# A hybrid decoder layer on one core: three low parts per group and two sums of weights made by adding transfers

## The chip, the cores and the metric

The kernel runs on one core of a Trainium2 chip. Its time is the device time of one launch in microseconds, the median of several runs. The core has a matrix engine (TensorE, PE in the profile, with its weight loads as PEld), VectorE (DVE), ScalarE (ACT), GpSimd (POOL) and SyncE (SP), which only issues transfers. Each engine works through its own list of instructions in order, and they meet at semaphores. All transfers run on the same 16 DMA engines; SyncE and GpSimd each have a queue to them.

## The reference

One layer over 1024 tokens of width 1024, all in float32, then a final RMSNorm:

```python
h = rmsnorm(x, norm_g[layer])
proj = h @ w_in[layer]
b_a, c_a, x_a, z_a, q, k, v, z_b, g_a, g_b = jnp.split(proj, split_points, axis=-1)
y_a = short_conv_branch(b_a, c_a, x_a, z_a, conv_w[layer], conv_b[layer], w_a_out[layer])
y_b = retention_branch(q, k, v, z_b, w_b_out[layer])
merged = jax.nn.sigmoid(g_a) * y_a + jax.nn.sigmoid(g_b) * y_b
x = x + merged @ w_o[layer]
```

`w_in` is 1024 by 12288. The convolution branch gates, filters over three positions and projects; the retention branch rotates q and k, runs a chunked recurrence in four heads, normalises, gates and projects.

## The kernel before, in words

**Stages.** First the values (two groups of Strassen products with the tokens as rows), then `h @ w_in` for all other columns in 20 groups (`GROUPS`), then retention, then the three output products. The change lies in the 20 groups.

**A group** makes 512 columns of the projection for all 1024 tokens: groups 0 and 1, and 18 and 19, are the merge gates, 2 to 9 the convolution branch, 10 to 17 q, k and z. It is one Strassen-Winograd step: the four quadrants of the group's weights (a, b, c, d, each 128 x 1024 floats, 512 KB) give four sums, S1 = b + d, S2 = S1 - a, S3 = a - b, S4 = c - S2, and seven products in the order 1, 6, 2, 5, 7, 3, 4 (`ORDER`). In groups 1 to 18 (`TWICE`) product 4 is a Strassen step of its own and takes two short units of quarters (`second_units`). So a group has eight units there, numbered on through all groups by `unit_at`; `place_of` and `columns_of` go back from a unit's number.

**A unit.** float32 weights are multiplied as a high part, rounded to the matrix engine's format, and a low part, which is the rest. ScalarE's `high` (L1088) copies the weights to the high half of a slot. VectorE's `low` (L1583) subtracts that from the weights and writes the low half. PE (L2486, L2488, L2489; the quarters L2430 to L2432) does three matmuls a tile: high by high, high by low, low by high, 24 in a unit. There are three slots (`SLOTS`), so the slot of unit u is free when unit u-3 has ended: the parts of unit u can be made while units u-2 and u-1 run.

```python
            nc.vector.tensor_tensor(slot[:, 1, :], src, slot[:, 0, :].bitcast(F32), ALU.subtract).then_inc(w_ready, 1)
```

**Buffers of weights.** Five buffers of 512 KB (`work`) change roles from group to group (`ROLES`). SyncE loads the next group's quadrant (L563) as soon as the low part of the last product that reads the buffer is made, in the order a, d, b, c; after these loads it issues the stores of the group before (gate stores, convolution output L610, q and k L584 to L636), again in program order.

**Sums.** GpSimd makes the four sums, `s1` (L878), `s3` (L883), `s2` (L889) and `s4` (L896), and the four quarter sums of the second step (`second_sums`, L903 to L908). In a conv group's successor it also multiplies three gates (`conv_gate`, L922, L926, L929), in that of a q/k/z group and in the group itself two sigmoid products each (`silu`, L914). The order in a group is written out by hand: gates or sigmoid products of the group before, second sums, S1, S3, S2 of the next group, then S4 of the next group.

**Results.** ScalarE keeps product 1 (`first`, L1187) and the first block (`c11`); VectorE adds the others from PSUM (`add`, L1729; `second_rest`, L1748). PE waits for these before it writes a bank again. ScalarE's and VectorE's lists are written by unit: in the turn of unit u they first make the parts of unit u+2.

Of the kernel before, what the change touches and what calls it, by code (L numbers as in the profile page):

```python
# [53 lines left out]
TILE_ORDER = [(0, 0), (0, 1), (0, 2), (0, 3), (1, 2), (1, 3), (1, 0), (1, 1)]  # L54
QUARTER = HALF // 2
SLOTS = 3
WARM_UP = 15
# [56 lines left out]


def place_of(u):

    return UNIT_TABLE[u - VALUE_UNITS] if u < UNITS else (GROUPS, u - UNITS)


def summed_until(g):

    return 16 + 4 * g + 4 * len([n for n in TWICE if n < g])


def second_summed(g, n):

    return summed_until(g) + 4 + n

# [142 lines left out]
def build(nc, x_t, columns, w_value, w_channel, w_last, x_rows, final_g, rope, tables, identity, out):  # L272
# [50 lines left out]
    def raw(name, area, low):  # L323
# [47 lines left out]
    work_in = [sem(f"work_in{n}") for n in range(5)]  # L371
    summed = sem("summed")
    w_hi, w_ready, unit_done = sem("w_hi"), sem("w_ready"), sem("unit_done")
# [4 lines left out]
    z_sig, z_made, conv_step, y_made, y_out = (sem(n) for n in ("z_sig", "z_made", "conv_step", "y_made", "y_out"))  # L378
    rope_in, turn_step, turn_hi, turn_lo, turn_out = (
        sem(n) for n in ("rope_in", "turn_step", "turn_hi", "turn_lo", "turn_out"))  # L380
    silu_sig_made, silu_made = sem("silu_sig_made"), sem("silu_made")
# [7 lines left out]
    qk_in, v_raw_in = ([sem(f"{n}{b}") for b in range(AHEAD)] for n in ("qk_in", "v_raw_in"))  # L389
    table_in, beside_q = sem("table_in"), sem("beside_q")  # L390
    score_full, rows_full, update_full, o_full = (sem(n) for n in ("score_full", "rows_full", "update_full", "o_full"))
# [22 lines left out]
    last_kept, last_sum, tile_done = (sem(n) for n in ("last_kept", "last_sum", "tile_done"))  # L414
    row_ready, row_out = sem("row_ready"), sem("row_out")

# [76 lines left out]
    def _(sp):  # L493
# [118 lines left out]
        def turn_stores(g):  # L612
# [17 lines left out]
            for n, half in enumerate((1, 0)):  # L630
                one, two = (tp_first, tp_v2) if half else (tp_c11, tp_v)
                sp.wait_ge(turn_lo, 4 * i + 2 * n + 2)
# [8 lines left out]
        for part in range(2):  # L641
            sp.dma_start(kept_d[:, part], t4_part(1, part).bitcast(F32)).then_inc(x_in[4], 16)
        for g in range(GROUPS):
            if g + 1 < GROUPS:
                sp.wait_ge(w_ready, unit_at(g, 2) + 1)
                sp.wait_ge(summed, summed_until(g) + 4)
                load_work(g + 1, "a", 0)
# [4 lines left out]
            if g + 1 < GROUPS:  # L652
                sp.wait_ge(w_ready, unit_at(g, 5) + 1)
                load_work(g + 1, "d", 3)
                sp.wait_ge(w_ready, unit_at(g, 7) + 1)
                load_work(g + 1, "b", 2)
                sp.wait_ge(w_ready, unit_at(g, 3) + 1)
                load_work(g + 1, "c", 1)
# [179 lines left out]
        for t in range(TT):  # L838
# [4 lines left out]
                .then_inc(row_out, 16)  # L843
        sp.wait_ge(row_out, 16 * TT)

    @block.gpsimd
    def _(pool):
# [25 lines left out]
        def s1(g):  # L873
            a, b, c, d, e = buffers(g)
            work_loaded(g, "b")
            work_loaded(g, "d")
            pool.wait_ge(w_ready, ended_at(g - 1) + 1 if g else unit_of(1, 3, 1) + 1)
            nc.gpsimd.tensor_tensor(e, b, d, ALU.add).then_inc(summed, 1)  # L878

        def s3(g):  # L880
            a, b, c, d, e = buffers(g)
            work_loaded(g, "a")
            nc.gpsimd.tensor_tensor(b, a, b, ALU.subtract).then_inc(summed, 1)  # L883

# [87 lines left out]

# [22 lines left out]

        pool.wait_ge(table_in, 16)
        v_low(0)
# [63 lines left out]
    def _(act):  # L1061
        def high(u):
# [14 lines left out]
            else:  # L1077
# [312 lines left out]
        def retention_begins(s):  # L1390

            act.wait_ge(table_in, 16)
            act.wait_ge(unit_done, unit_at(GROUPS - 1, 2) + 1)
# [178 lines left out]
    def _(dve):  # L1572
        def low(u):
            dve.wait_ge(w_hi, u + 1)
            if u < VALUE_UNITS:
# [140 lines left out]
        def add(g, product):  # L1716
# [11 lines left out]
            dst, src = {6: (v, one), 5: (v2, one), 7: (v2, v2), 3: (one, one), 4: (v, v)}[product]  # L1728
            nc.vector.tensor_tensor(dst, at, src, ALU.add).then_inc(sum_made, 1)  # L1729

        def second_first(g):

            dve.wait_ge(unit_done, unit_at(g, 4) + 1)
            at = tp_v[g % 2][:, 0, 0:QUARTER]
            nc.vector.tensor_tensor(at, psum[:, second_bank(g), 0:QUARTER], at, ALU.add).then_inc(value_sum, 1)

        def second_rest(g):
# [4 lines left out]
            for n, (quarters, bank, c) in enumerate(((slice(1, 4), z, 0), (slice(1, 4, 2), z + 1, 0),  # L1742
# [4 lines left out]
                product = psum[:, bank:bank + 1, c:c + QUARTER].broadcast_to([P, 2 if n else 3, QUARTER])  # L1747
                nc.vector.tensor_tensor(at, product, at, ALU.add).then_inc(value_sum, 1)  # L1748

# [60 lines left out]
        def turn(g, n, step):  # L1810
# [7 lines left out]
            if step == 0:  # L1818
                after(g, 4 if n else 3)
                dve.wait_ge(rope_in, 16)  # L1820
                if n:
# [20 lines left out]
        def turned(g, n):  # L1842
            i, m = g - QZS.start, g % 2
            one, two = (a[m][:, 0, :] for a in ((tp_c11, tp_v) if n else (tp_first, tp_v2)))
            dve.wait_ge(turn_hi, 4 * i + 2 * n + 1)
            nc.vector.tensor_tensor(one.bitcast(F32R), one, two, ALU.subtract).then_inc(turn_lo, 1)
            dve.wait_ge(turn_hi, 4 * i + 2 * n + 2)
            nc.vector.tensor_tensor(turn_a[n][:, :].bitcast(F32R), turn_a[n][:, :], turn_b[n][:, :], ALU.subtract)\
                .then_inc(turn_lo, 1)

        def score_decayed(s):
            h = s % HEADS
            dve.wait_ge(score_full, s + 1)
            dve.wait_ge(table_in, 16)
            if s >= 2:
# [509 lines left out]
    def _(pe):  # L2365
# [19 lines left out]
        def value_unit(u):  # L2385
# [31 lines left out]
            last.then_inc(unit_done, 1)  # L2417

        def second_units(g):

# [19 lines left out]

            pe.wait_ge(w_ready, u + 1)
            pe.wait_ge(sum_made, 5 * g + sums_until(ORDER, 7))
# [4 lines left out]
            product_of_quarters(u, 2, second("T4"), c21).then_inc(unit_done, 1)  # L2447
            pe.wait_ge(w_ready, u + 2)
            product_of_quarters(u + 1, 2, second("T1"), five, start=True)
# [5 lines left out]
        def unit(g, product):  # L2455
            u = unit_at(g, product)
            pe.wait_ge(w_ready, u + 1)
            if product == 4 and g == TWICE.stop:
# [293 lines left out]
```

## Time and profile before

| | |
|---|---|
| median of 3 runs | 1368.17 us (1368.11 to 1369.27) |
| span of the profiled execution | 1366.5 us |
| granted clock of TensorE, mean | 0.999 |
| busy: PE, DVE, ACT, POOL | 1354.6, 1063.1, 591.4, 473.3 us |
| transfers | 212.74 MB, mean 156 GB/s |

The span is from the first to the last instruction of the one profiled execution; no other time is given for that execution, and the median stands 1.7 us above its span. Busy time is that of instructions, each engine by itself; matmuls overlap one another, so PE's busy time tells when it works and not how well it is filled. Waits, stretches and timelines are views of the same execution, in microseconds from the start of the span.

### The profile page before, as it was taken

The page shows a single profiled execution, that of the slowest core. Times are in us where ns is not written, and L with a number is a line of the kernel's source. Part 1 is how long each engine was busy: PE and PEld are TensorE (multiplying, and loading weights), DVE is VectorE, ACT ScalarE, POOL GpSimd, SP SyncE. Part 2 cuts the span into 40 slices and gives each one's busy share as a digit, 9 for nine tenths or more (in the row PEclk, how much of TensorE's full clock was granted, in tenths as well). Part 3 has the DMA queues.
Part 4 walks back from the last instruction along what each step waited for, and adds up shares of the span by engine and source line. Part 5 has one row for each costly group of instructions (what it writes and reads, how often), then busy time and mean ns, then how long its engine had stood idle before and what let it go on. Part 6 is the DMA issues. An engine that isn't in the chain of part 4 may idle for free.

```text
span 1366.5 us, 16902 instructions
## 1 busy us (share of the span) xinstructions
PE 1354.6 (99%) x6498; PEld 1138.4 (83%) x6498; DVE 1063.1 (78%) x1053; ACT 591.4 (43%) x801; POOL 473.3 (35%) x349
## 2 busy tenths in 40 slices
PE   9999999999999999999999999999999999999997
PEld 7888888888888888888888888888888888888886
DVE  6898474578877777788888888747776998788887
ACT  7843233323222233234333333438778434433445
POOL 0100232244555554555555666415454001100002
PEclk9999999999999999999999999999999999999999
DMA  9746313322212222355443444657767699945443
GB/s 338 215 128 216 114 56 124 124 77 77 77 50 63 74 62 62 109 154 154 138 140 124 116 146 141 198 193 254 264 229 261 142 327 312 233 164 200 161 86 124
DMA packets 106128, 212.74 MB, mean 156 GB/s; under 512 B 6977, under 2 KB 49089, under 8 KB 101185
## 3 DMA queue, kind: packets, MB, share of 16 engines
q1 hardware_dynamic: 103024, 193.82, 42.4%
q0 software_dynamic: 2880, 17.83, 6.6%
q8 instruction: 52, 0.85, 0.3%
q14 instruction: 28, 0.22, 0.0%
q10 hardware_dynamic: 144, 0.02, 0.0%
HBM read 148.20 MB, written 55.05 MB: 149 GB/s over the span
## 4 chain that ended last, share of the span: by engine, by line
PE 95%; issue 1%; ACT 1%; DVE 1%; POOL 1%; DMA 0%; SPq 0%; POOLq 0%; DVEq 0%; ACTq 0%
PE psum L2488 16%; PE psum L2489 16%; PE psum L2486 16%; PE psum L2623 7%; PE psum L2625 7%; PE psum L2624 7%; PE psum L2413 4%; PE psum L2415 4%; PE psum L2416 4%; PE psum L2430 2%; PE psum L2432 2%; PE psum L2431 2%; PE psum L2531 2%; PE psum L2533 2%; PE psum L2532 2%
## 5 line engine op out<-in xcount | busy, mean ns | idle before, releaser
L2488 PE MATMUL psum<-hc,slots 128*128 128x512 f32 x976 | 379.8, 389 | 0.0
L2486 PE MATMUL psum<-hc,slots 128*128 128x512 f32 x976 | 379.8, 389 | 0.0
L2489 PE MATMUL psum<-hc,slots 128*128 128x512 f32 x976 | 379.8, 389 | 0.0
L1088 ACT ACTIVATE slots<-work 128x1024 fp32r<-128x1024 f32 (+1 forms) x158 | 162.0, 1036 | 435.9 <-PE psum L2489 329.0
L1583 DVE TENSOR_TENSOR slots<-work,slots 128x1024 fp32r<-128x1024 f32 (+1 forms) x158 | 228.6, 1448 | 39.0 <-ACT slots L1088 39.0
L2489 PEld LDWEIGHTS psum<-hc,slots 128*128 128x128 f32 x976 | 183.2, 188 | 38.1
L2486 PEld LDWEIGHTS psum<-hc,slots 128*128 128x128 f32 x976 | 183.2, 188 | 37.5
L2488 PEld LDWEIGHTS psum<-hc,slots 128*128 128x128 f32 x976 | 183.2, 188 | 37.3
L1348 ACT ACTIVATE last_slot<-arena 128x1024 fp32r<-128x1024 f32 x112 | 118.6, 1062 | 163.0 <-PE psum L2625 156.8
L2623 PE MATMUL psum<-last_slot 128*128 128x512 f32 (+1 forms) x452 | 175.3, 388 | 0.0
L2625 PE MATMUL psum<-last_slot 128*128 128x512 f32 (+1 forms) x452 | 175.0, 387 | 0.0
L2624 PE MATMUL psum<-last_slot 128*128 128x512 f32 (+1 forms) x452 | 175.0, 387 | 0.0
L1900 DVE TENSOR_TENSOR last_slot<-arena,last_slot 128x1024 fp32r<-128x1024 f32 x112 | 135.7, 1222 | 30.4 <-ACT last_slot L1348 29.8
L2624 PEld LDWEIGHTS psum<-last_slot 128*128 128x128 f32 x452 | 84.9, 188 | 17.4
L2625 PEld LDWEIGHTS psum<-last_slot 128*128 128x128 f32 x452 | 84.9, 188 | 17.4
L2623 PEld LDWEIGHTS psum<-last_slot 128*128 128x128 f32 x452 | 84.9, 188 | 17.2
L903 POOL TENSOR_TENSOR work<-work 128x256 f32<-128x256 f32 x18 | 16.3, 906 | 234.7 <-DVE slots L1583 234.7
L2413 PE MATMUL psum<-slots,hc 128*128 128x512 f32 x224 | 88.2, 394 | 1.3 <-DVE slots L1583 1.3
L2416 PE MATMUL psum<-slots,hc 128*128 128x512 f32 x224 | 87.2, 389 | 0.0
L2415 PE MATMUL psum<-slots,hc 128*128 128x512 f32 x224 | 87.2, 389 | 0.0
L878 POOL TENSOR_TENSOR work<-work,work 128x1024 f32<-128x1024 f32 x20 | 48.3, 2414 | 95.8 <-DVE slots L1583 95.8
L1729 DVE TENSOR_TENSOR tp_v<-psum,tp_v 128x1024 f32<-128x1024 f32 x40 | 48.7, 1218 | 35.9 <-PE psum L2489 35.9
(214 smaller groups left out, 2331.2 us busy)
## 6 DMA issues: line engine op xcount, KB each, us to landing
work<-w_channel SPq DMA_DIRECT2D x80, 512.0 KB, 3.7
arena<-w_last SPq DMA_DIRECT2D x19, 1024.0 KB, 7.5
qk<-qk_scratch SPq DMA_DIRECT2D x32, 512.0 KB, 3.4
arena<-w_last POOLq DMA_DIRECT2D x9, 1024.0 KB, 11.4
v_raw<-value_scratch SPq DMA_DIRECT2D x32, 256.0 KB, 3.7
arena<-gate_scratch SPq DMA_DIRECT2D x16, 512.0 KB, 7.1
value_c<-w_value SPq DMA_DIRECT2D x10, 512.0 KB, 4.8
rows_of_x<-x_rows SPq DMA_DIRECT2D x8, 512.0 KB, 8.8
```

The costliest lines, as they stand in the source:

```text
L1088: nc.scalar.activation(slots[:, u % SLOTS, 0, 0:columns_of(u)], src, ACT.Copy).then_inc(w_hi, 1)
L1583: nc.vector.tensor_tensor(slot[:, 1, :], src, slot[:, 0, :].bitcast(F32), ALU.subtract).then_inc(w_ready, 1)
L1900: nc.vector.tensor_tensor(slot[:, 1, :, :], pair_at(group, product, j), slot[:, 0, :, :].bitcast(F32), ALU.subtract).then_inc(last_ready, 1)
L2413: nc.tensor.matmul(bank, x_high, w_high, start=product in starts and i == 0 and kk == 0, stop=False, skip_group_check=True)
L2415: nc.tensor.matmul(bank, x_high, w_low, start=False, stop=False, skip_group_check=True)
L2416: last = nc.tensor.matmul(bank, x_low, w_high, start=False, stop=i == 1 and kk == 1, skip_group_check=True)
L2486: nc.tensor.matmul(bank, slot[:, 0, w], x_high, start=product in STARTS and j == 0, stop=False, skip_group_check=True)
L2488: nc.tensor.matmul(bank, slot[:, 0, w], x_low, start=False, stop=False, skip_group_check=True)
L2489: last = nc.tensor.matmul(bank, slot[:, 1, w], x_high, start=False, stop=j == 3, skip_group_check=True)
L2623: nc.tensor.matmul(bank, l_high, r_high, start=start, stop=False, skip_group_check=True)
L2624: nc.tensor.matmul(bank, l_high, r_low, start=False, stop=False, skip_group_check=True)
L2625: return nc.tensor.matmul(bank, l_low, r_high, start=False, stop=stop, skip_group_check=True)
```

## The change

In groups 1 to 18 the low parts of products 2, 5 and 7 are no longer made by VectorE. ScalarE first writes the negated high part to the low half of the slot, then the high part as before. GpSimd then issues a transfer from the weights' buffer to that low half that adds to its target (`low` of GpSimd, on the semaphores `low_in`). PE and SyncE wait for the landing instead of VectorE's semaphore (`low_made`).

In all groups S3 and S4 are made by transfers too: each adds a quadrant, read again from HBM, to the buffer. They carry the signs differently: all four sums are additions now, products 3 and 4 have their parts negated (`negated`; the low part by a scaled subtraction on VectorE), and VectorE's additions from PSUM become subtractions, as many and of the same sizes.

GpSimd's list in a group is now: transfer for product 2, S4 of this group, gate 1 (conv) or sigmoid product 2 (q/k/z), transfer for product 5, gates 0 and 2 or sigmoid product 3, transfer for product 7, second sums, S1, S3, S2 of the next group. The rest of the diff, left out here, renames or shares semaphores (`low_begun` is `w_start`, `table_in` is `x_start`, and so on) with the counts moved accordingly.

```diff
@@ -53,6 +53,7 @@
 
 TILE_ORDER = [(0, 0), (0, 1), (0, 2), (0, 3), (1, 2), (1, 3), (1, 0), (1, 1)]
 QUARTER = HALF // 2
+TRANSFERRED = (2, 5, 7)
 SLOTS = 3
 WARM_UP = 15
 
...
@@ -113,6 +114,33 @@
     return 3 * QUARTER if u >= VALUE_UNITS and place_of(u)[0] in TWICE and place_of(u)[1] == 6 else 2 * HALF
 
 
+def by_transfer(u):
+
+    g, n = place_of(u)
+    return u >= VALUE_UNITS and g in TWICE and ORDER[min(n, 6)] in TRANSFERRED
+
+
+def by_vector(u):
+
+    return len([v for v in range(u + 1) if not by_transfer(v)])
+
+
+def transfers(u):
+
+    return 16 + len([v for v in range(u + 1) if by_transfer(v)])
+
+
+def landed(u):
+
+    return 16 * len([v for v in range(u % SLOTS, u + 1, SLOTS) if by_transfer(v)])
+
+
+def negated(u):
+
+    g, n = place_of(u)
+    return u >= VALUE_UNITS and ORDER[min(n, 6)] in (3, 4)
+
+
 def place_of(u):
 
     return UNIT_TABLE[u - VALUE_UNITS] if u < UNITS else (GROUPS, u - UNITS)
...
@@ -120,12 +148,12 @@
 
 def summed_until(g):
 
-    return 16 + 4 * g + 4 * len([n for n in TWICE if n < g])
+    return 16 + 2 * g + 4 * len([n for n in TWICE if n < g])
 
 
 def second_summed(g, n):
 
-    return summed_until(g) + 4 + n
+    return summed_until(g) + 2 + n
 
 
 def second_added(g, n):
...
@@ -640,21 +671,28 @@
         sp.wait_ge(h_ready, made(4))
         for part in range(2):
             sp.dma_start(kept_d[:, part], t4_part(1, part).bitcast(F32)).then_inc(x_in[4], 16)
+        def low_made(u):
+            if by_transfer(u):
+                sp.wait_ge(w_hi, u + 1)
+                sp.wait_ge(low_in[u % SLOTS], landed(u))
+            else:
+                sp.wait_ge(w_ready, by_vector(u))
+
         for g in range(GROUPS):
             if g + 1 < GROUPS:
-                sp.wait_ge(w_ready, unit_at(g, 2) + 1)
-                sp.wait_ge(summed, summed_until(g) + 4)
+                low_made(unit_at(g, 2))
+                sp.wait_ge(summed, summed_until(g) + 2)
                 load_work(g + 1, "a", 0)
             if g == TWICE.stop:
                 sp.wait_ge(unit_done, ended_at(g - 1) + 1)
                 for part in range(2):
                     sp.dma_start(t4_part(1, part).bitcast(F32), kept_d[:, part]).then_inc(x_in[4], 16)
             if g + 1 < GROUPS:
-                sp.wait_ge(w_ready, unit_at(g, 5) + 1)
+                low_made(unit_at(g, 5))
                 load_work(g + 1, "d", 3)
-                sp.wait_ge(w_ready, unit_at(g, 7) + 1)
+                low_made(unit_at(g, 7))
                 load_work(g + 1, "b", 2)
-                sp.wait_ge(w_ready, unit_at(g, 3) + 1)
+                low_made(unit_at(g, 3))
                 load_work(g + 1, "c", 1)
             if g:
                 stores[kind_of(g - 1)](g - 1)
...
@@ -874,38 +912,44 @@
             a, b, c, d, e = buffers(g)
             work_loaded(g, "b")
             work_loaded(g, "d")
-            pool.wait_ge(w_ready, ended_at(g - 1) + 1 if g else unit_of(1, 3, 1) + 1)
+            pool.wait_ge(w_ready, by_vector(ended_at(g - 1) if g else unit_of(1, 3, 1)))
             nc.gpsimd.tensor_tensor(e, b, d, ALU.add).then_inc(summed, 1)
 
         def s3(g):
-            a, b, c, d, e = buffers(g)
-            work_loaded(g, "a")
-            nc.gpsimd.tensor_tensor(b, a, b, ALU.subtract).then_inc(summed, 1)
+
+            pool.wait_ge(summed, summed_until(g) + 1)
+            pool.dma_start(work[ROLES[g]["b"]][:, :], w_channel[g, 0], accum_op=ALU.add).then_inc(s3_in, 16)
 
         def s2(g):
             a, b, c, d, e = buffers(g)
-            pool.wait_ge(w_ready, unit_at(g, 1) + 1)
-            pool.wait_ge(summed, summed_until(g) + 1)
-            nc.gpsimd.tensor_tensor(a, e, a, ALU.subtract).then_inc(summed, 1)
+            pool.wait_ge(w_ready, by_vector(unit_at(g, 1)))
+            nc.gpsimd.tensor_tensor(a, e, a, ALU.add).then_inc(summed, 1)
 
         def s4(g):
-            a, b, c, d, e = buffers(g)
-            work_loaded(g, "c")
-            pool.wait_ge(w_ready, unit_at(g, 6) + 1)
-            pool.wait_ge(summed, summed_until(g) + 3)
-            nc.gpsimd.tensor_tensor(a, c, a, ALU.subtract).then_inc(summed, 1)
+
+            pool.wait_ge(w_ready, by_vector(unit_at(g, 6)))
+            pool.wait_ge(summed, summed_until(g) + 2)
+            pool.dma_start(work[ROLES[g]["a"]][:, :], w_channel[g, 1], accum_op=ALU.add).then_inc(s4_in, 16)
 
         def second_sums(g):
 
             d = work[ROLES[g]["d"]]
             a11, a12, a22, a21 = (d[:, n * QUARTER:(n + 1) * QUARTER] for n in range(4))
-            pool.wait_ge(w_ready, unit_at(g, 4) + 1)
+            pool.wait_ge(w_ready, by_vector(unit_at(g, 4)))
             nc.gpsimd.tensor_tensor(a22, a21, a22, ALU.add).then_inc(summed, 1)
             nc.gpsimd.tensor_tensor(a21, a11, a21, ALU.subtract).then_inc(summed, 1)
             pool.wait_ge(summed, second_summed(g, 1))
             nc.gpsimd.tensor_tensor(a11, a22, a11, ALU.subtract).then_inc(summed, 1)
             pool.wait_ge(summed, second_summed(g, 3))
             nc.gpsimd.tensor_tensor(a12, a12, a11, ALU.subtract).then_inc(summed, 1)
+
+        def low(g, product):
+
+            u = unit_at(g, product)
+            if by_transfer(u):
+                pool.wait_ge(low_begun, transfers(u))
+                pool.dma_start(slots[:, u % SLOTS, 1, :].bitcast(F32), work[ROLES[g][{2: "c", 5: "e", 7: "b", 3: "a"}[product]]][:, :],
+                               accum_op=ALU.add).then_inc(low_in[u % SLOTS], 16)
 
         def silu(g, j):
             i, m = g - QZS.start, g % 2
...
@@ -948,15 +992,20 @@
         for g in range(GROUPS):
             turn, turned = kind_of(g) == "turn", g > 0 and kind_of(g - 1) == "turn"
             conv = g > 0 and kind_of(g - 1) == "conv"
+            low(g, 2)
+            if g:
+                s4(g)
+            if conv:
+                conv_gate(g - 1, 1)
+            if turned:
+                silu(g - 1, 2)
+            low(g, 5)
             if conv:
                 conv_gate(g - 1, 0)
-            if turned:
-                silu(g - 1, 2)
-            if conv:
-                conv_gate(g - 1, 1)
                 conv_gate(g - 1, 2)
             if turned:
                 silu(g - 1, 3)
+            low(g, 7)
             if g in TWICE:
                 second_sums(g)
             if turn:
...
@@ -967,8 +1016,6 @@
                 s2(g + 1)
             if turn:
                 silu(g, 1)
-            if g + 1 < GROUPS:
-                s4(g + 1)
 
         def v_low(s):
             pool.wait_ge(v_hi, s + 1)
...
@@ -1083,9 +1130,15 @@
                 elif product in (1, 2, 4):
                     act.wait_ge(work_in[ROLES[g][role]], 16 * LOADED[g + 1][ROLES[g][role]])
                 else:
-                    act.wait_ge(summed, summed_until(g) + (5, 7, 6, 3).index(product) + 1)
+                    if product in (5, 6):
+                        act.wait_ge(summed, summed_until(g) + (5, 6).index(product) + 1)
+                    else:
+                        act.wait_ge(s3_in if product == 7 else s4_in, 16 * (g + 1))
                 src = work[ROLES[g][role]][:, 0:columns_of(u)]
-            nc.scalar.activation(slots[:, u % SLOTS, 0, 0:columns_of(u)], src, ACT.Copy).then_inc(w_hi, 1)
+            if by_transfer(u):
+                nc.scalar.activation(slots[:, u % SLOTS, 1, :], src, ACT.Copy, scale=-1.0).then_inc(low_begun, 1)
+            nc.scalar.activation(slots[:, u % SLOTS, 0, 0:columns_of(u)], src, ACT.Copy,
+                                 scale=-1.0 if negated(u) else 1.0).then_inc(w_hi, 1)
 
         def high_start(k):
 
...
@@ -1571,6 +1624,8 @@
     @block.vector
     def _(dve):
         def low(u):
+            if by_transfer(u):
+                return
             dve.wait_ge(w_hi, u + 1)
             if u < VALUE_UNITS:
                 vg, product, i = value_of(u)
...
@@ -1580,7 +1635,11 @@
                 role = {1: "a", 6: "a", 2: "c", 5: "e", 7: "b", 3: "a", 4: "d"}[ORDER[min(n, 6)]]
                 src = work[ROLES[g][role]][:, 0:columns_of(u)]
             slot = slots[:, u % SLOTS, :, 0:columns_of(u)]
-            nc.vector.tensor_tensor(slot[:, 1, :], src, slot[:, 0, :].bitcast(F32), ALU.subtract).then_inc(w_ready, 1)
+            if negated(u):
+                nc.vector.scalar_tensor_tensor(slot[:, 1, :], src, -1.0, slot[:, 0, :].bitcast(F32), ALU.mult, ALU.subtract)\
+                    .then_inc(w_ready, 1)
+            else:
+                nc.vector.tensor_tensor(slot[:, 1, :], src, slot[:, 0, :].bitcast(F32), ALU.subtract).then_inc(w_ready, 1)
 
         def loaded(vg, role, i):
             dve.wait_ge(value_in[role][i], 16 * (vg + 1))
...
@@ -2416,6 +2478,13 @@
                     last = nc.tensor.matmul(bank, x_low, w_high, start=False, stop=i == 1 and kk == 1, skip_group_check=True)
             last.then_inc(unit_done, 1)
 
+        def low_made(u):
+            if by_transfer(u):
+                pe.wait_ge(w_hi, u + 1)
+                pe.wait_ge(low_in[u % SLOTS], landed(u))
+            else:
+                pe.wait_ge(w_ready, by_vector(u))
+
         def second_units(g):
 
             u, x, z = unit_at(g, 4), set_at(g, 4), second_bank(g)
...
```

## Rows read from the trace of the kernel before

**Rows 1.** The page: its head line and its busy line.

```profile
span 1366.5 us, 16902 instructions
...
PE 1354.6 (99%) x6498; PEld 1138.4 (83%) x6498; DVE 1063.1 (78%) x1053; ACT 591.4 (43%) x801; POOL 473.3 (35%) x349
```

**Rows 2.** Waits of PE, longest first: engine, line, releaser, us in total, times, longest.

```profile
PE psum L2413 <- DVE slots L1583: 1.3, 1, 1.3
PE psum L2590 <- POOL small L850: 1.1, 1, 1.1
PE psum L2531 <- POOL v_parts L976: 1.0, 2, 0.5
```

**Rows 3.** Busy time by stretch: groups 1 to 18, group 9, group 17.

```profile
core 0: us, PE busy (x) PEld busy (x) DVE busy (x) ACT busy (x) POOL busy (x), PEclk, DMA share, GB/s
200.02:876.82 676.80, 676.80 (x3350) 575.49 (x3349) 521.35 (x490) 227.25 (x266) 346.02 (x200) 1.00 0.36 108
...
500.82:538.42 37.60, 37.60 (x189) 31.97 (x187) 28.84 (x24) 10.81 (x12) 18.89 (x12) 1.00 0.25 70
...
801.59:839.19 37.60, 37.60 (x188) 31.97 (x188) 31.73 (x33) 14.39 (x18) 21.82 (x13) 1.00 0.45 140
```

**Rows 4.** Timeline of PE, group 9: start, us, line, operation.

```profile
500.82 0.39 PE L2486 MATMUL psum<-hc,slots 128*128 128x512 f32 x1
...
511.71 0.39 PE L2486 MATMUL psum<-hc,slots 128*128 128x512 f32 x1
```

**Rows 5.** Timeline of VectorE (DVE) around the start of group 9.

```profile
497.21 1.79 DVE L1583 TENSOR_TENSOR slots<-work,slots 128x1024 fp32r<-128x1024 f32 x1
...
503.34 1.22 DVE L1583 TENSOR_TENSOR slots<-work,slots 128x1024 fp32r<-128x1024 f32 x1
...
504.48 1.22 DVE L1729 TENSOR_TENSOR tp_v<-psum,tp_v 128x1024 f32<-128x1024 f32 x1
```

**Rows 6.** Timeline of GpSimd (POOL) around the start of group 9.

```profile
499.08 2.78 POOL L889 TENSOR_TENSOR work<-work,work 128x1024 f32<-128x1024 f32 x1 [1.16 <-DVE slots L1583]
...
504.69 2.40 POOL L896 TENSOR_TENSOR work<-work,work 128x1024 f32<-128x1024 f32 x1 [2.83 <-DVE slots L1583]
...
507.04 2.28 POOL L922 TENSOR_TENSOR gate_z<-gate_z,tp_first 128x512 f32<-128x512 f32 x1
...
509.29 1.74 POOL L926 TENSOR_TENSOR gate_z<-gate_z,tp_v 128x512 f32<-128x512 f32 x1
...
511.10 2.16 POOL L929 TENSOR_TENSOR gate_z<-gate_z,tp_v 128x512 f32<-128x512 f32 x1
```

**Rows 7.** Timeline of ScalarE (ACT) in the first 7 us of group 9.

```profile
501.95 2.02 ACT L1088 ACTIVATE slots<-work 128x1024 fp32r<-128x1024 f32 x2 [3.99 <-POOL work L889]
506.47 1.07 ACT L1088 ACTIVATE slots<-work 128x1024 fp32r<-128x1024 f32 x1 [2.50 <-PE psum L2489]
507.44 1.01 ACT L1187 ACTIVATE tp_first<-psum 128x1024 f32<-128x1024 f32 x1
```

**Rows 8.** Transfers of the span: GpSimd's queue; issues, KB, us to landing.

```profile
q0 software_dynamic: 2880, 17.83, 6.6%
...
work<-w_channel SPq DMA_DIRECT2D x80, 512.0 KB, 3.7
...
arena<-arena POOLq DMA_DIRECT2D x6, 512.0 KB, 9.9
...
value_c<-value_first POOLq DMA_DIRECT2D x1, 1024.0 KB, 6.9
```

**Rows 9.** Busy time by stretch: the first 4.4 us of group 17.

```profile
801.60:806.00 4.40, 4.40 (x21) 3.64 (x21) 3.21 (x4) 1.96 (x3) 3.61 (x2) 1.00 0.00 0
```

**Rows 10.** Timeline: an issue of GpSimd, and VectorE beside it.

```profile
1175.99 0.86 POOL L1023 DMA_DIRECT2D arena<-w_last  x1 [1.61 <-DMA arena<-w_last]
...
1176.39 1.22 DVE L1900 TENSOR_TENSOR last_slot<-arena,last_slot 128x1024 fp32r<-128x1024 f32 x1
```

**Rows 11.** SyncE: its queue's waits for GpSimd, and its first store in group 17.

```profile
SPq L646 <- POOL work L896: 331.4, 18, 22.9
...
820.78 0.43 SPq L584 DMA_DIRECT2D silu_scratch<-tp_c  x1
```

More of the change, by code:

```diff
@@ L371, in build @@
     work_in = [sem(f"work_in{n}") for n in range(5)]
-    summed = sem("summed")
+    low_begun, low_in = w_start, [sem(f"low_in{n}") for n in range(SLOTS)]
+    summed, s3_in, s4_in = sem("summed"), sem("s3_in"), sem("s4_in")
     w_hi, w_ready, unit_done = sem("w_hi"), sem("w_ready"), sem("unit_done")
@@ L378, in build @@
     z_sig, z_made, conv_step, y_made, y_out = (sem(n) for n in ("z_sig", "z_made", "conv_step", "y_made", "y_out"))
-    rope_in, turn_step, turn_hi, turn_lo, turn_out = (
-        sem(n) for n in ("rope_in", "turn_step", "turn_hi", "turn_lo", "turn_out"))
+    rope_in = x_in[6]
+    turn_step, turn_out = (
+        sem(n) for n in ("turn_step", "turn_out"))
+    turn_hi, turn_lo = w_start_hi, w_start_ready
     silu_sig_made, silu_made = sem("silu_sig_made"), sem("silu_made")
@@ L389, in build @@
     qk_in, v_raw_in = ([sem(f"{n}{b}") for b in range(AHEAD)] for n in ("qk_in", "v_raw_in"))
-    table_in, beside_q = sem("table_in"), sem("beside_q")
+    table_in, beside_q = x_start, sem("beside_q")
     score_full, rows_full, update_full, o_full = (sem(n) for n in ("score_full", "rows_full", "update_full", "o_full"))
@@ L414, in build @@
     last_kept, last_sum, tile_done = (sem(n) for n in ("last_kept", "last_sum", "tile_done"))
-    row_ready, row_out = sem("row_ready"), sem("row_out")
+    row_ready, row_out = sem("row_ready"), x_in[5]
     final_in, row_squared, row_var, row_scaled = ident_in, squared, var_made, kept_scaled
@@ L631, in turn_stores @@
                 one, two = (tp_first, tp_v2) if half else (tp_c11, tp_v)
-                sp.wait_ge(turn_lo, 4 * i + 2 * n + 2)
+                sp.wait_ge(turn_lo, 1 + 4 * i + 2 * n + 2)
                 store_tp(g, by_chunk(two[m][:, 0, :]), chunks(half, 0))
@@ L843, in _ @@
                 .then_inc(row_out, 16)
-        sp.wait_ge(row_out, 16 * TT)
+        sp.wait_ge(row_out, 16 + 16 * TT)
     @block.gpsimd
@@ L994, in quarter @@
             return tiles(AT[group][role][c], 4)
-        pool.wait_ge(table_in, 16)
+        pool.wait_ge(table_in, 32)
         v_low(0)
@@ L1390, in retention_begins @@
         def retention_begins(s):
-            act.wait_ge(table_in, 16)
+            act.wait_ge(table_in, 32)
             act.wait_ge(unit_done, unit_at(GROUPS - 1, 2) + 1)
@@ L1728, in add @@
             dst, src = {6: (v, one), 5: (v2, one), 7: (v2, v2), 3: (one, one), 4: (v, v)}[product]
-            nc.vector.tensor_tensor(dst, at, src, ALU.add).then_inc(sum_made, 1)
+            if product in (6, 5):
+                nc.vector.tensor_tensor(dst, at, src, ALU.subtract).then_inc(sum_made, 1)
+            else:
+                nc.vector.tensor_tensor(dst, src, at, ALU.subtract).then_inc(sum_made, 1)
         def second_first(g):
@@ L1734, in second_first @@
             at = tp_v[g % 2][:, 0, 0:QUARTER]
-            nc.vector.tensor_tensor(at, psum[:, second_bank(g), 0:QUARTER], at, ALU.add).then_inc(value_sum, 1)
+            nc.vector.tensor_tensor(at, at, psum[:, second_bank(g), 0:QUARTER], ALU.subtract).then_inc(value_sum, 1)
         def second_rest(g):
@@ L1747, in second_rest @@
                 product = psum[:, bank:bank + 1, c:c + QUARTER].broadcast_to([P, 2 if n else 3, QUARTER])
-                nc.vector.tensor_tensor(at, product, at, ALU.add).then_inc(value_sum, 1)
+                nc.vector.tensor_tensor(at, at, product, ALU.subtract).then_inc(value_sum, 1)
         def t4_quarter(n):
@@ L1819, in turn @@
                 after(g, 4 if n else 3)
-                dve.wait_ge(rope_in, 16)
+                dve.wait_ge(rope_in, 32)
                 if n:
@@ L1844, in turned @@
             one, two = (a[m][:, 0, :] for a in ((tp_c11, tp_v) if n else (tp_first, tp_v2)))
-            dve.wait_ge(turn_hi, 4 * i + 2 * n + 1)
+            dve.wait_ge(turn_hi, 1 + 4 * i + 2 * n + 1)
             nc.vector.tensor_tensor(one.bitcast(F32R), one, two, ALU.subtract).then_inc(turn_lo, 1)
-            dve.wait_ge(turn_hi, 4 * i + 2 * n + 2)
+            dve.wait_ge(turn_hi, 1 + 4 * i + 2 * n + 2)
             nc.vector.tensor_tensor(turn_a[n][:, :].bitcast(F32R), turn_a[n][:, :], turn_b[n][:, :], ALU.subtract)\
@@ L1853, in score_decayed @@
             dve.wait_ge(score_full, s + 1)
-            dve.wait_ge(table_in, 16)
+            dve.wait_ge(table_in, 32)
             if s >= 2:
@@ L2417, in value_unit @@
             last.then_inc(unit_done, 1)
+        def low_made(u):
+            if by_transfer(u):
+                pe.wait_ge(w_hi, u + 1)
+                pe.wait_ge(low_in[u % SLOTS], landed(u))
+            else:
+                pe.wait_ge(w_ready, by_vector(u))
         def second_units(g):
@@ L2439, in second @@
                 return lambda part: second_part(name, part)
-            pe.wait_ge(w_ready, u + 1)
+            low_made(u)
             pe.wait_ge(sum_made, 5 * g + sums_until(ORDER, 7))
@@ L2447, in second_units @@
             product_of_quarters(u, 2, second("T4"), c21).then_inc(unit_done, 1)
-            pe.wait_ge(w_ready, u + 2)
+            low_made(u + 1)
             product_of_quarters(u + 1, 2, second("T1"), five, start=True)
@@ L2456, in unit @@
             u = unit_at(g, product)
-            pe.wait_ge(w_ready, u + 1)
+            low_made(u)
             if product == 4 and g == TWICE.stop:
```

## The prediction

> **What bounds the kernel now.** I read the page first: the matrix engine (PE) is busy 1354.6 of 1366.5 us [rows 1]. A busy PE need not be a full one, so I next asked for its waits: the longest three are 1.3, 1.1 and 1.0 us, and none belongs to the loop of groups (its lines are 2430 to 2432 and 2486 to 2489) [rows 2]. Then the stretches: from 200.02 to 876.82 us, which is groups 1 to 18, PE is busy all 676.80 us, 37.60 us per group, in a convolution group as in a q/k/z group [rows 3]. Last the timeline of PE: product 1 of group 9 starts at 500.82 and product 2, two units later, at 511.71 [rows 4]; that is 48 matmuls in 10.89 us, 0.227 us each, with no hole between units. A unit of 24 matmuls lasts 5.44 us. Below, times "in" count from a group's first matmul (500.82 in group 9): products 1, 6, 2, 5, 7, 3 begin at 0, 5.44, 10.89, 16.33, 21.77 and 27.2 in, the two quarter units at 32.7 and 34.8, and the next group at 37.6.
>
> So PE's own work sets the time of all 18 groups that the change touches. VectorE (521 us busy there), GpSimd (346) and ScalarE (227) [rows 3] all lie beside it. What they give up is worth nothing unless PE waits for it, and it doesn't. The change can only be neutral or add waits. The question is whether each low part still arrives before its unit.
>
> **What is removed.** Three low parts per group leave VectorE (1.22 us each [rows 5]) and two sums leave GpSimd (2.4 us each, the price of the row of the fourth sum [rows 6]). Nobody on the path waits for them: gain 0. Products 3 and 4 keep theirs, now as a scaled subtraction; a few hundredths of a microsecond on VectorE, hidden.
>
> **What is added: ScalarE.** Three more copies per group of about 1.05 us [rows 7]. ScalarE idles before most copies (2.50 us before the one at 506.47 [rows 7]). The copy that keeps product 1 (507.44, 1.01 us long [rows 7]) moves from 6.6 to about 7.8 in and ends at 8.8; product 2, which needs its bank, starts at 10.89. Cost 0, margin 2.1 us.
>
> **What is added: the transfers.** Each moves 512 KB and adds it to its target. No transfer of that kind runs in these groups before, so I bound it by the others of GpSimd's queue. That queue moved 17.83 MB (34 pieces of 512 KB) in 6.6% of the span [rows 8]: 90.2 us of all 16 engines, 2.65 us a piece. The best of 1024 KB, alone on the engines, landed 6.9 us after issue [rows 8]; less two pieces of 2.65 that leaves 1.6 us fixed. One piece alone: 1.6 + 2.65 = 4.25 us, which I take, because the start of a group is a stretch with a DMA share of 0.00 [rows 9]. The other end is the row of six 512 KB transfers issued together, 9.9 us in the median [rows 8]; most of that is queueing behind each other. The lower end, half of the 6.9, is 3.45.
>
> Now the three dates, with the queue of GpSimd and its first-in-first-out transfers.
>
> Product 2. Its slot is free when the group begins. Ahead of it on ScalarE stands the copy for product 6, which waits for the second sum on GpSimd (499.08 for 2.78 us) [rows 6, 7]; that sum waits for the low part made at 497.21 for 1.79 us [rows 5]. With the third sum gone from GpSimd I take 1.22 for that low part and 2.4 for the sum: 500.85. Then copy for 6 until 502.0, the negated copy of product 2 until 503.0, 2.2 in. Landing 2.2 + 4.25 = 6.5 in; wanted at 10.89. Margin 4.4 us.
>
> The fourth sum, now a transfer, is issued once product 6's low part is made (503.34 + 1.22 [rows 5], 3.7 in); wanted by product 3's copy at 16.33 in. Hidden.
>
> Product 5. The slot is free at 5.44, the negated copy is done at 6.6 in. GpSimd has by then issued two transfers (0.86 us each [rows 10]) and run the gate that stands between (1.74 us [rows 6]) after the sum of product 4, which ends at 504.48 + 1.22, 4.9 in [rows 5]: free at about 6.7. Issue at 6.7. But its data stand behind the other two: 2.2 + 1.6 + 3 x 2.65 = 11.8 in, and one load of weights shares the engines (3.7 us from issue to landing [rows 8], so at most 3.7 more): 11.8 to 15.5 in, against 16.33. Margin 0.8 to 4.5 us: the thinnest. (In a q/k/z group one sigmoid product of the group before, L914, stands on GpSimd ahead of this issue and one behind it, in place of one gate and two; I take the gates as the longer case.)
>
> Product 7. The slot is free at 10.89, the copy is done at 12.1. GpSimd runs the two moved gates first (2.28 + 2.16 us [rows 6], from about 7.6 to 12.0). Landing 12.1 + 4.25 = 16.4, or 20.1 with a load beside it, against 21.77. Margin 1.7 to 5.4 us.
>
> The third sum is a transfer from about 33.5 in, wanted at 10.9 in of the next group; hidden even at 9.9 us. VectorE's last product of a convolution group now finds its gate at 12.0 in rather than 12.4 (511.10 + 2.16 [rows 6]): no wait.
>
> **SyncE's queue.** Loads for the next group now wait for landings instead of VectorE: the first no longer waits for the fourth sum (18 waits, 331.4 us in total before [rows 11]). They shift by at most 4 us, and weights are wanted some 15 us after that. The many stores of a q/k/z group (the first at 820.78, 19.2 in [rows 11]) stand in program order behind the wait for product 7's landing, so they can't hold up that transfer. Total DMA time rises by five pieces, 13.3 us per 37.6, on a share of 0.36 [rows 3]: 0.71, in a q/k/z group 0.80 [rows 3]. It fits.
>
> **Sum.** Removed 0, ScalarE 0, three transfers 0, two sums 0: span 1366.5, which stands 1.7 below the median of the runs, 1368.17. I predict 1368.2.
>
> **Rival 1, transfers late (slower).** Place: the wait ahead of product 2. If 512 KB takes the 9.9 us of the six, it lands at 12.1 in, 1.2 us after its date; product 5 (6.7 + 9.9 = 16.6, date now 17.5) and 7 (22.0, date 23.0) are covered by that same delay. Price 18 x 1.2 = 22 us: 1390. It decides from 8.7 us between issue and landing. A smaller form is product 5 landing behind its two forerunners, some tenths each, up to 1375. For: five pieces a group where there were none, and 1024 KB rows of this queue at 10 us and more. Against: the engines are idle where product 2's transfer runs [rows 9].
>
> **Rival 2, GpSimd is held up at issuing (slower).** Its tensor operations stretch beside VectorE (gates of one size take 1.74 to 2.28 us [rows 6]). If each issue were held for two operations of VectorE, 2 x 1.22 us [rows 10], product 5's transfer would be issued by 13.8 in and land at 17.2, 0.9 late; after both gates product 7's would be issued by 21.5 and land at 24.9, 3.1 us late: 18 x 3.1 = 56, 1424. It decides from about 1.6 us of holding per issue (15.2 + 4 x 1.6 = 21.6 in). Against: an issue of 0.86 us ran into a VectorE operation that reads two operands from SBUF, and neither was stretched [rows 10]. The Trainium skill, page "SBUF — State Buffer", section "SBUF: two separate sides", speaks for this rival: VectorE in a two-port mode keeps GpSimd from writing descriptors. By that rule the sum would be 1424, by the row 1368.
>
> **Rival 3, faster.** 0.227 us for 512 columns is more than 512 / 2.4 GHz = 0.213 (the granted clock is 1.00 [rows 3]). If the 0.0136 us were strife with GpSimd and VectorE at the memory, 108 long units x 24 x 0.0136 = 35 us could be had in full, 1333. Against: the busy PE time of a group is the same 37.60 with a DMA share of 0.25 and 0.45 and with GpSimd at 18.9 and 21.8 us [rows 3].
>
> That the transfers don't happen as written I give nothing: each has a waiter on PE.
>
> **How the numbers follow.** Forecast 0.76, its own range 1367.2 to 1369.6. Rival 1 0.16 (of it a third below 1378), rival 2 0.05, rival 3 0.03. A measurement can tell about 0.2%, 2.7 us, from no change. Faster 0.03, same 0.76, slower 0.21. The range from 1366.5 to 1378 takes in the forecast and the small forms of rival 1, about 0.81.
>
> **What would show it.** Right: the list of PE's waits still has nothing in lines 2430 to 2489, groups 37.60 us apart; 512 KB adds land 4 to 7 us after issue; VectorE some 66 us less busy (54 x 1.22), GpSimd some 95 less (40 x 2.4), ScalarE 57 more, GpSimd's DMA queue at a share of some 25%. Wrong: waits of PE before product 2 released by a DMA (rival 1), issues of GpSimd longer than 1.6 us with products 5 and 7 late (rival 2), a spacing of matmuls under 0.227 us (rival 3), or any PE wait for ScalarE, whose copies I took as hidden.

## The result, and the profile after

| | before | after |
|---|---|---|
| median of 13 runs each | 1368.32 us (1367.91 to 1369.27) | 1371.16 us (1369.58 to 1373.66) |
| ratio after / before | | 1.0021, 95% interval 1.0014 to 1.0028 |
| span of the profiled execution | 1366.5 us | 1367.8 us |

The change costs 0.2%, 2.8 us. That is small, but the interval excludes no change. Busy times of the changed kernel (busy us, share, instructions) and GpSimd's queue:

```profile
PE 1356.0 (99%) x6498; PEld 1138.2 (83%) x6498; DVE 965.7 (71%) x999; ACT 640.7 (47%) x855; POOL 431.0 (32%) x403
...
q0 software_dynamic: 16416, 67.12, 26.9%
```

VectorE gave up 97 us [rows 1], ScalarE took on 49, GpSimd gave up 42, and GpSimd's queue took 26.9% of the transfer engines' time instead of 6.6% [rows 1, 8]. None of that says where the time went. The loss shows in the stretch of groups 1 to 18 (columns as in [rows 3]), which is 678.68 us long, where the kernel before needs 676.65 from the first matmul of group 1 to that of group 19; then group 9, group 12 and group 13 by themselves:

```profile
199.43:878.11 678.68, 677.72 (x3349) 574.80 (x3348) 426.66 (x434) 276.48 (x320) 314.09 (x254) 1.00 0.74 176
...
500.42:538.10 37.68, 37.68 (x188) 31.88 (x187) 23.12 (x21) 13.53 (x15) 17.55 (x15) 1.00 0.62 140
...
614.07:652.46 38.39, 37.85 (x188) 31.88 (x187) 27.08 (x30) 17.10 (x21) 18.86 (x16) 1.00 0.86 208
...
652.46:690.05 37.59, 37.59 (x188) 31.96 (x187) 27.34 (x30) 17.11 (x21) 18.61 (x16) 1.00 0.85 207
```

The stretch lost 2.0 us, not 2.8: the profiled execution, 1369.58 us, is the fastest of the 13. Its span grew by only 1.3 us because the part ahead of group 1 was 0.6 us shorter (199.43 against 200.05 us). In the profiles of the changed kernel and its variants that part takes 199.1 to 201.3 us, so below the stretch is compared and not the span.

Group 13 is as before; group 12 is 0.8 us longer, group 9 0.1 us. The timeline of PE in group 12 shows where, at the first matmul of product 5, 17.04 us in:

```profile
630.18 0.39 PE L2558 MATMUL psum<-hc,slots 128*128 128x512 f32 x1
631.11 0.47 PE L2555 MATMUL psum<-hc,slots 128*128 128x512 f32 x1 [0.54 <-issue]
631.42 0.40 PE L2557 MATMUL psum<-hc,slots 128*128 128x512 f32 x1
```

630.18 to 631.11 is 0.93 us where 0.227 is the rule, and the step after it is 0.31; together 0.8 us too long. The list of waits of PE in this stretch holds only this:

```profile
PE psum L2555 <- issue: 0.9, 2, 0.5
```

The reader should see two things. The wait carries no releaser ("issue"), so the name doesn't lead to the transfer. And it lists 0.9 us in two waits, where the stretch lost 2.0: a matmul's modelled end lies 0.16 us behind the start of the next, so a stop shorter than that counts as busy (group 9: 37.68 of 37.68 busy, yet 0.1 us long). The distance from group start to group start finds them all: groups 3, 9, 10, 11, 12, 15 and 17 are longer than 37.587, by 0.31, 0.10, 0.65, 0.14, 0.81, 0.08 and 0.05 us.

Landings below are those of the list of issues. The expectations count from the end of a transfer's last packet in the trace, some 0.3 to 0.4 us earlier: their 15.9 us is a listed landing of about 16.1 to 16.2, and their 14.4 to 16.6 is 14.7 to 17.0.

What PE waited for stands in the list of issues and GpSimd's timeline. Product 5's transfer in group 12 (KB, us from issue to landing):

```profile
621.09 0.88 POOL L951 DMA_DIRECT2D slots<-work  x1 [0.80 <-ACT slots L1139]
```
```profile
slots<-work POOLq DMA_DIRECT2D x1, 512.0 KB, 9.9
```

621.09 + 9.9 = 630.99; PE goes on at 631.11. In group 13 the same row reads 8.5 after an issue at 659.48, which is 15.5 in, and nothing waits. Over all 18 groups the order is the same: the later product 5 lands, the longer the group (12: 16.95 in and 0.81 us; 10: 16.78 and 0.65; 3: 16.45 and 0.31; 9: 16.24 and 0.10), and all groups with a landing up to 16.1 keep their 37.59 us.

### The profile page after: what moved, and what is told of

Read it like the earlier page. It is cut to its first block, busy times and chain, and to the rows that moved or that the text cites. A ratio compares the mean times of both kernels' runs of the same rounds, so it can differ in the third digit from the quotient of the medians.

```text
span 1367.8 us, 16980 instructions
## 1 busy us (share of the span) xinstructions
PE 1356.0 (99%) x6498; PEld 1138.2 (83%) x6498; DVE 965.7 (71%) x999; ACT 640.7 (47%) x855; POOL 431.0 (32%) x403
## 3 DMA queue, kind: packets, MB, share of 16 engines
q0 software_dynamic: 16416, 67.12, 26.9%
## 4 chain that ended last, share of the span: by engine, by line
PE 91%; ACT 2%; DVE 2%; issue 2%; DMA 1%; POOL 1%; SPq 1%; POOLq 0%; ACTq 0%; DVEq 0%
PE psum L2555 16%; PE psum L2557 16%; PE psum L2558 16%; PE psum L2692 7%; PE psum L2693 7%; PE psum L2694 7%; PE psum L2475 3%; PE psum L2478 3%; PE psum L2477 3%; PE psum L2499 2%; PE psum L2501 2%; PE psum L2500 2%; PE psum L2600 2%; PE psum L2602 2%; PE psum L2601 2%
## 5 line engine op out<-in xcount | busy, mean ns | idle before, releaser
L2555 PE MATMUL psum<-hc,slots 128*128 128x512 f32 x976 | 380.3, 390 | 1.0 <-issue 0.9
L2555 PEld LDWEIGHTS psum<-hc,slots 128*128 128x128 f32 x976 | 183.2, 188 | 40.2 <-issue 3.0
L1789 DVE TENSOR_TENSOR tp_v<-psum,tp_first 128x1024 f32<-128x1024 f32 x40 | 48.9, 1223 | 94.5 <-PE psum L2558 94.5
L1639 DVE SCALAR_TENSOR_TENSOR slots<-work,slots 128x1024 fp32r<-128x1024 f32 (+1 forms) x58 | 65.9, 1136 | 56.0 <-ACT slots L1140 56.0
L2693 PEld LDWEIGHTS psum<-last_slot 128*128 128x128 f32 x452 | 84.9, 188 | 17.1
L1139 ACT ACTIVATE slots<-work 128x1024 fp32r<-128x1024 f32 x54 | 57.0, 1056 | 78.2 <-PE psum L2558 78.2
L939 POOL TENSOR_TENSOR work<-work 128x256 f32<-128x256 f32 x18 | 16.2, 898 | 201.0 <-DVE slots L1639 201.0
```

Source lines behind the costliest of these rows:

```text
L2555: nc.tensor.matmul(bank, slot[:, 0, w], x_high, start=product in STARTS and j == 0, stop=False, skip_group_check=True)
L2693: nc.tensor.matmul(bank, l_high, r_low, start=False, stop=False, skip_group_check=True)
```

## The experiments

**1. Product 5 back on VectorE.**

```diff
-TRANSFERRED = (2, 5, 7)
+TRANSFERRED = (2, 7)
```

> Product 5's low part is made by VectorE again; products 2 and 7 and the two sums stay transfers. Theory A (the 2 to 3 us are waits for product 5's transfer, which lands 14.4 to 16.6 us into a group while its unit begins at 16.3): no matmul is spaced over 0.24 us in groups 1 to 18, groups 37.59 to 37.60 us apart, median within 0.5 us of the kernel before. Theory B (any transfers of this number disturb PE, through fetches of instructions or the like): still 1.5 to 2 us slower, gaps at other places of the group. Theory C (the copies of ScalarE delay something): two thirds of the loss stay.

Measured: 1367.52 us beside 1368.22 of the kernel before, ratio 0.9995 (0.9986 to 1.0004). No spacing over 0.24 us, all groups 37.587:

```profile
200.86:877.40 676.54, 676.54 (x3349) 575.41 (x3348) 445.09 (x452) 259.44 (x302) 298.30 (x236) 1.00 0.66 163
```

Four of the five transfers per group stay, with two thirds of the extra copies, and the loss is gone, where theories B and C let most of it stay. Experiment 4, which keeps all of both, settles it.

**2. Only the sums by transfers.**

```diff
-TRANSFERRED = (2, 5, 7)
+TRANSFERRED = ()
```

> No low part is made by a transfer; only the sums S3 and S4 are, and the signs are as in the changed kernel. Theory A: as the kernel before within 0.5 us, no gaps. Theory B: a part of the loss in proportion to the transfers, 2 of 5, about 1 us. Theory D (the sums themselves cost something): 1 to 3 us slower.

Measured: 1367.96 us, ratio 0.9997 (0.9988 to 1.0006); groups 1 to 18 take 676.54 us. The two sums, with their signs turned, cost nothing (theory D falls).

**3. S4 issued behind product 5's transfer.**

```diff
             low(g, 2)
-            if g:
-                s4(g)
             if conv:
                 conv_gate(g - 1, 1)
             if turned:
                 silu(g - 1, 2)
             low(g, 5)
+            if g:
+                s4(g)
```

> All transfers as in the changed kernel, but S4 is issued behind product 5's transfer rather than ahead of it. Theory A: product 5 lands by 12 to 13.5 us into the group, all gaps go, median within 0.5 us of the kernel before. S4 lands by 16, wanted at 16.5 by a copy that has 10 us to spare. Theory B and C: the loss stays at 2 to 3 us.

Measured: 1369.19 us, ratio 1.0010 (1.0001 to 1.0019). The stops before product 5 are all gone; it lands 11.8 to 14.4 us in. So S4 ahead of it was one part. But about half of the loss stayed in the profile (1.1 of 2.0 us; by the medians, 1.0 of 2.8), at other places, which I had not expected. S4, expected by 16, lands up to 18.4 in and now stands ahead of product 7's transfer, which lands up to 21.7 in, against 21.8: groups 14 and 18 stop there for about 0.1 us. And groups 12, 16 and 18 stop in their last quarter products, for 0.1, 0.03 and 0.7 us, in a wait for VectorE. Of PE in groups 1 to 18, then VectorE and GpSimd in group 18:

```profile
PE psum L2499 <- DVE tp_v L1797: 0.6, 1, 0.6
```
```profile
858.66 1.23 DVE L1639 SCALAR_TENSOR_TENSOR slots<-work,slots 128x1024 fp32r<-128x1024 f32 x1 [3.88 <-ACT slots L1140]
...
873.81 2.61 DVE L1642 TENSOR_TENSOR slots<-work,slots 128x1024 fp32r<-128x1024 f32 x1
876.34 0.41 DVE L1797 TENSOR_TENSOR tp_v<-tp_v,psum 128x256 f32<-128x256 f32 x1
```
```profile
872.92 2.41 POOL L916 TENSOR_TENSOR work<-work,work 128x1024 f32<-128x1024 f32 x1 [2.99 <-DVE slots L1639]
```

The low part of the next group's product 1 took 2.61 us instead of 1.22 while S1 ran on GpSimd, and the quarter addition behind it, which PE waits for, came late. The traces show how S4 leads there. In group 18 S4 lands 18.4 in, past the 16.5 at which product 3's copy wants it; product 3's low part (858.66) starts 19.6 in instead of 17.6 as in the changed kernel. Those 2 us pass down VectorE's list, and S1, which waits for the low parts of this group, starts at 33.8 in instead of 31.9, on top of that low part at 34.7. In groups 12 and 16 low part and S1 are late by 1.1 us each, and the low part of product 1 takes 2.5 and 2.4 us; in the changed kernel it takes 1.2 to 1.4 in these groups, and PE doesn't stop there. In the convolution groups S4 is late as well, but S1 keeps its place at 29.9 in.

**4. The load behind product 5's landing.**

```diff
                 low_made(unit_at(g, 2))
                 sp.wait_ge(summed, summed_until(g) + 2)
+                low_made(unit_at(g, 5))
                 load_work(g + 1, "a", 0)
```

> SyncE issues the load of the next group's first quadrant only after product 5 has landed; the rest as in the changed kernel. Theory A with the load of SyncE's queue as the part that makes it late: product 5 lands 1.5 to 2.5 us sooner (about 13.5 in), gaps go, median within 0.5 us of the kernel before. If S4 ahead of it alone makes it late: it lands no sooner than 15 in and a loss of 1 us or more stays. Theory B and C: the loss stays.

Measured: 1367.66 us, ratio 0.9997 (0.9988 to 1.0006). All transfers and all copies of the change, and no loss: theories B and C fall. Product 5 lands 13.2 to 14.7 in from group 2 on. The whole stretch, and group 12:

```profile
199.12:875.67 676.55, 676.55 (x3350) 575.42 (x3348) 427.02 (x434) 276.51 (x320) 314.23 (x254) 1.00 0.72 177
...
612.56:650.15 37.59, 37.59 (x189) 31.97 (x187) 27.17 (x30) 17.11 (x21) 18.83 (x16) 1.00 0.83 210
```

The transfer of group 12, issued at 619.58, landed in 7.0 us instead of 9.9:

```profile
slots<-work POOLq DMA_DIRECT2D x1, 512.0 KB, 7.0
```

What the load does to it shows in the DMA share (second to last column) of group 9. In the changed kernel the load is issued at 507.93 and S4's last packets end at about 510.9; load and product 5's transfer are then both queued:

```profile
507.50:510.50 3.00, 3.00 (x15) 2.50 (x14) 2.96 (x2) 1.50 (x2) 2.92 (x3) 1.00 0.96 165
510.50:513.00 2.50, 2.50 (x13) 2.07 (x12) 1.70 (x3) 1.49 (x2) 1.50 (x2) 1.00 0.77 224
```

Without the load the same place of the same group, 0.6 us earlier on the clock of this run, has the engines full:

```profile
506.90:509.90 3.00, 3.00 (x15) 2.50 (x14) 2.96 (x2) 1.48 (x2) 2.92 (x3) 1.00 0.98 173
509.90:512.40 2.50, 2.50 (x13) 2.07 (x12) 1.70 (x3) 1.50 (x2) 1.50 (x2) 1.00 1.03 205
```

The load delays the transfer of group 9 by 9.2 - 6.3 = 2.9 us, as in group 12 (9.9 - 7.0). For part of that time the engines' share is only 0.77, though they move more bytes than without the load (the last column, 224 against 205 GB/s). How the two transfers share the engines in that time no run here shows.

**5. The changed kernel again.** No edit.

> The changed kernel itself, beside the next two. Theory A (PE waits where product 5's transfer lands later than about 15.9 us into the group): the groups that are longer than 37.59 us are those with such a landing, and no others; sum of their excess 1.5 to 4 us; median 1370 to 1372.

Measured: 1371.58 us, ratio 1.0015 (1.0006 to 1.0023) on another chip, where the kernel before took 1369.50. Its groups 1 to 18 take 679.55 us, 2.9 over the kernel before. The two longest are again those with the latest landings: 17.02 in and 0.86 us longer (group 18), 16.85 and 0.73 (group 12); those that land by 16.0 are 37.587. The rule holds, but which groups are hit differs: 3, 9, 10, 11, 12, 15, 17 in the first profile, mainly 5, 7, 10, 12, 17, 18 in this one. So the loss is a sum of near misses. The spread of the runs doesn't show it clearly: 4.1 us against 1.4 before in the first measurement, but 2.4 against 2.3 in this one.

**6. One more transfer ahead of product 5's.**

```diff
+            if g in TWICE:
+                pool.dma_start(extra_d[g], w_channel[g, 1]).then_inc(extra_out, 16)
             low(g, 5)
```

> One more transfer of 512 KB per group (18 in all; HBM to a place in HBM that nobody reads) is issued on GpSimd's queue just ahead of product 5's. Theory A: product 5 lands 2 to 3 us later, at 17 to 19 us, every group is 1 to 3 us longer and the kernel 18 to 50 us slower; each group's excess is its landing less 15.9. A rival, that transfers of low parts start on their own and a queued one ahead does not matter: as the changed kernel, 1370 to 1372.

Measured: 1398.70 us, ratio 1.0216 (1.0199 to 1.0233). From group 2 on product 5 lands 17.1 to 18.4 in, once at 19.6, and groups are longer by 0.92 to 2.31 us, one by 5.09. For the excess of a group 16.1 is taken from its landing:

| run, group | landing, us in | less 16.1 | group longer by |
|---|---|---|---|
| changed kernel, 12 | 16.95 | 0.85 | 0.81 |
| this run, 2 | 17.10 | 1.0 | 0.97 |
| this run, 12 | 18.02 | 1.9 | 1.89 |
| this run, 9 | 18.16 | 2.1 | 2.04 |
| this run, 10 | 19.62 | 3.5 | 5.09 |

Group 10 is the exception, and the landing explains 3.5 us of it. 3.60 us lie between the starts of two matmuls there (569.45 to 573.05). PE then went on at full clock for 0.9 us, and from 573.9 to 577.3 its granted clock was half, 1.2 instead of 2.4 GHz: its matmuls started 0.43 us apart instead of 0.227, which is the other 1.6 us.

```profile
574.00:577.00 3.00, 3.00 (x8) 2.31 (x8) 0.00 (x0) 0.00 (x0) 0.00 (x0) 0.50 0.67 195
```

After the other stops in these groups, the longest 2.4 us between two starts, the clock stays full. The stretch and the waits of PE in it:

```profile
201.27:907.57 706.30, 682.77 (x3349) 575.07 (x3348) 428.55 (x434) 276.45 (x320) 324.41 (x272) 1.00 0.75 183
```
```profile
PE psum L2559 <- ACT slots L1144: 15.8, 10, 2.0
PE psum L2559 <- issue: 7.7, 7, 3.2
```

706.30 - 676.65 = 29.7 us is the whole loss (29.2 by the medians). The waits' names mislead once more: L1144 is ScalarE's copy of the high part, done some 10 us before PE goes on. PE waits on two semaphores there, and the view names the copy and not the landing.

**7. The same, with the load behind product 5.** The edits of 4 and 6 together.

> The same extra transfer, with the load of the next group's first quadrant behind product 5's landing as in the fourth experiment. Theory A: product 5 lands 2 to 3 us later than the 13 to 14 of that experiment, 15 to 17; groups with a landing after 15.9 are longer by the difference, 0 to 20 us slower in all, at least 15 us less than with the load ahead.

Measured: 1374.17 us, ratio 1.0036 (1.0023 to 1.0049). Product 5 lands 15.1 to 17.0 in from group 2 on; the groups with a landing at 16.4 or later are longer, by 0.3 to 0.9 us, and no others; groups 1 to 18 take 682.58 us, 5.9 over the kernel before. That is 24.5 us less than in 6, for one wait in SyncE's list.

## Why the prediction was right, and where it wasn't

The time, 1371.16, lies in the stated range, and PE set the pace as argued. The forecast, 1368.2 and no change, missed by 3 us and lies outside its own range, 1367.2 to 1369.6, which had a chance of 0.76. What came is the small form of rival 1, which had about 0.05; the wide range was right only because it took that in. Of the signs that were to show the forecast right, three failed: PE has waits at product 5 (L2555), seven groups are longer than 37.60 us, and landings took up to 9.9 us instead of 4 to 7.

- **What is removed gains nothing: right.** With VectorE at 427 instead of 521 us in groups 1 to 18 the matmuls keep their pace; experiment 4 takes 676.55 us against 676.65. That speaks against rival 3 too: a fifth of VectorE's work is gone there, and the spacing stays 0.227 us. Its 35 us in full were never at stake, since most of that work stayed.
- **ScalarE's copies cost nothing: right.** Experiment 4 has all of them and loses nothing.
- **Product 2: right in cost, 1.0 us off in time.** Its transfer was issued 2.9 in, not 2.2: the second sum still took 2.76 us rather than my 2.4, and 0.3 us pass from the end of the copy (503.00) to the issue (503.30), which I had left out; it landed in 4.6 us (4.25 forecast), 7.5 in, against 10.89.
- **Product 5: the step that failed.** The prediction had it landing 11.8 to 15.5 in, against 16.33, and called it the thinnest margin. It landed at up to 630.99 - 614.07 = 16.9. The term that was too small is the chain of three transfers, 11.8. Without the load it is 13.4 in group 9 and 14.0 in group 12 (experiment 4). In group 9 the first is issued 0.7 later; it lands in 4.6 us rather than 4.25; S4, which reads its weights from HBM, lands 3.4 us behind it rather than 2.65; product 5 another 2.5 behind that. The load then adds 2.9 us in both groups. My bound of 3.7 for the load was wide enough, but it stood on the short chain. Experiments 3 and 4 take S4 and the load away from product 5's transfer, experiment 1 the transfer itself, and each removes the stops before product 5; experiment 6 puts a transfer ahead of it, and they grow.
- **Product 7: right.** Landed 17.3 to 19.5 in, against 21.77; forecast 16.4 to 20.1.
- **Rival 1** came true in its smaller form, "product 5 landing behind its two forerunners, some tenths each". Its main form, at product 2, did not: product 2's transfer took 4.5 to 6.2 us, not 9.9. Even the upper end of product 5's own sum, 15.5, would not have brought it.
- **Rival 2 fell.** Issues in groups 1 to 18 took 0.86 to 0.99 us, also beside VectorE, with one of 1.20 in group 1. The rival's sums took 3.45 us from issue to landing, where the prediction's own figure was 4.25 and the shortest measured is 4.5. The section of the Trainium skill's page "SBUF — State Buffer" cited for it, "SBUF: two separate sides", speaks of VectorE in a two-port mode; whether any operation here ran in one no row shows, so the rule is not tested, only this use of it.
- **SyncE's queue** had been costed for what its loads lose; what they do to the transfers beside them stood only as that bound of 3.7. The first load ran at that place before too. It was issued 7.4 us into a convolution group (508.20 in group 9); now it waits for product 2's landing, which mostly comes at 7.5. In groups 12 to 18 it was issued at 8.5 and is now at 7.2 to 7.7. What is new is that a transfer with a date runs there. That collision was the thing to ask for.
- **Busy times.** VectorE lost 97 us where I said 66, since the low parts that remain in groups 1 to 18 also became shorter, 1.25 us in the mean for the plain ones instead of 1.53 (the lists by line of both kernels). That fewer of them run beside GpSimd's sums fits, but no run singles it out. ScalarE gained 49 (57 forecast). GpSimd lost 42 (95 forecast): the 40 sums had taken 105, but issues of transfers count as busy, 94 of about 0.88 us, and give back 83; its gates and sigmoid products became some 17 us shorter in all. The queue's share is 26.9% (25% forecast).

## What to carry to other kernels

Where the matrix engine is never idle, moving work off its helpers gains nothing and each new transfer has a date. Add up every transfer that stands ahead of the tightest one in its queue, and then what other queues have under way at the same moment, loads that were harmless before included. Measure by the distance between repeated points of the busy engine, not by the list of waits. If such a step is wanted for other reasons, hold back loads that have time to spare until the transfer with the date has landed: here that one wait brought back all of the loss, though no version beat the kernel before by more than the interval of its ratio.

## What was not expected of the hardware

- Load and adding transfer together left the 16 engines at a share of 0.77 for 2.5 us with both queued, against 1.03 in the same place without the load, at 224 against 205 GB/s.
- A subtraction on VectorE took 2.61 us instead of 1.22 beside a sum on GpSimd, both reading two operands from SBUF, and this reached PE (experiment 3).
- After one stop of PE, 3.60 us between the starts of two matmuls, the granted clock was half for 3.4 us (experiment 6, group 10); after the other stops of that run's groups, up to 2.4 us, it stayed full.
- A landing is seen late by little: from the end of the last data packet to PE's first matmul some 0.4 us, from the listed landing some 0.1 (630.99 to 631.11).
